# The second layer's attention output product as three fp32r passes, its weights split inside the attention

## The diff under test

The output product takes three passes over high and low fp32r parts. ScalarE writes the weights' high part and VectorE the low part, one slot at a time, after the units 10, 15, 20 and 25 of the attention (VectorE two units later). The attention's columns are split instead of copied, into x_high by ScalarE and x_low by VectorE. Each of the four weight slots now takes a second ring slot beside it, for the parts. `out_product_split`, `weight_high`, `weight_low`, `split_tiles` and `cols_low` are already in use in other stages.

```diff
@@ -62,6 +62,7 @@
 HC = 256
 HY_SLOTS = 5
 SW_HQ, SW_HKV, SW_HD, SW_WINDOW = 16, 4, 64, 128
+SW_SPLIT_UNITS = (10, 15, 20, 25)
 E_N, E_FF, CAP = 16, 1024, 2 * S // 16
 
 RING = 12
@@ -225,7 +226,7 @@
 
 
 HIGH_STAGES = ("x_cols", "ffn_norm0", "da_cols", "mix_norm0", "xa_cols0", "xa_norm0", "ffn_norm1", "mix_norm1", "xa_cols1",
-               "xa_norm1", "mod_norm0")
+               "xa_norm1", "mod_norm0", "sw_cols")
 
 ADA_QUADS = 2 * NMOD * D // SLOT
 
@@ -355,7 +356,7 @@
     ada(5)()
     plan.add("sw_att", tiles=3 * NT * SW_HQ, units=NT * SW_HQ)
     plan.add("sw_cols", tiles=4)
-    plan.add("sw_out", loads=4, acc=1)
+    plan.add("sw_out", loads=8, splits=4, acc=1)
     norm("moe_norm1")
     plan_moe(plan, 1)
     plan.add("last_norm", rows=NT, norms=NT)
@@ -841,7 +842,7 @@
             load_ada(4)
             load_rows_out(plan["sw_q"].loads, io["sw_w_in"], 3)
             load_ada(5)
-            load_rows_out(plan["sw_out"].loads, io["sw_w_out"], 2)
+            load_rows_out(plan["sw_out"].loads, io["sw_w_out"], 2, 2)
             experts(1)
             for j in range(NT):
                 sp.wait_ge(rows_ready, plan["last_norm"].rows + j + 1)
@@ -1728,8 +1729,7 @@
             attention("sw_att", SW_HQ, sw_scores, lambda k, h: sw_v[:, k, (h // 4) * SW_HD:(h // 4 + 1) * SW_HD], SW_HD,
                       lambda j: 4, probs=sw_probs, turned_p=sw_turned)
             out_to_cols("sw_cols", "sw_att", SW_HQ)
-            all_read(plan["sw_cols"].tiles)
-            out_product("sw_out")
+            out_product_split("sw_out", "sw_cols")
             normed_to_cols("moe_norm1", h_main)
             experts(1)
 
@@ -1811,7 +1811,7 @@
                 for j in range(NT):
                     cols_from_rows(plan[stage].tiles + 2 * j, j * P)
 
-            def attention(stage, heads, exps, key_tiles, turned_p=turned_p):
+            def attention(stage, heads, exps, key_tiles, turned_p=turned_p, between={}):
                 units = NT * heads
                 order = attention_order(units)
                 at = plan[stage]
@@ -1825,6 +1825,8 @@
                     if v < units:
                         act.wait_ge(low_ready, at.units + v + 1)
                         exps(v, at.tiles + order["s", v])
+                        if v in between:
+                            between[v]()
 
             def da_exps(u, t):
                 w = (u // DA_H + 1) * P
@@ -2153,8 +2155,10 @@
             for g in range(2):
                 copy_tile(t + 4 + g, sw_k_cols[:, g, :], work[:, (t + g) % 4, :])
             ada_out(5)
-            attention("sw_att", SW_HQ, sw_exps, lambda j: 4, turned_p=sw_turned)
-            rows_to_cols("sw_cols")
+            attention("sw_att", SW_HQ, sw_exps, lambda j: 4, turned_p=sw_turned,
+                      between={u: (lambda k=k: weight_high("sw_out", k)) for k, u in enumerate(SW_SPLIT_UNITS)})
+            for j in range(NT):
+                split_tiles(plan["sw_cols"].tiles + 2 * j, j)
             norm("moe_norm1")
             experts(1)
             for j in range(NT):
@@ -2397,13 +2401,15 @@
                 returned[0] += rows
                 dve.wait_ge(rows_used, returned[0])
 
-            def attention(stage, heads, begin, weigh, width, weighed=False):
+            def attention(stage, heads, begin, weigh, width, weighed=False, between={}):
                 units = NT * heads
                 order = attention_order(units)
                 at = plan[stage]
                 for v in range(units + 3):
                     if v < units:
                         begin(v, at.tiles + order["s", v], v // heads, v % heads)
+                        if v - 2 in between:
+                            between[v - 2]()
                     if 0 <= v - 1 < units:
                         read_out(dve, at.tiles + order["s", v - 1])
                         weigh(v - 1)
@@ -3008,7 +3014,10 @@
                 step.settle()
                 step(nc.vector.reciprocal(sh, sh))
 
-            attention("sw_att", SW_HQ, sw_begin, sw_weigh, SW_HD)
+            attention("sw_att", SW_HQ, sw_begin, sw_weigh, SW_HD,
+                      between={u: (lambda k=k: weight_low("sw_out", k)) for k, u in enumerate(SW_SPLIT_UNITS)})
+            for j in range(NT):
+                cols_low(plan["sw_cols"].tiles + 2 * j, j)
             mod_norm("moe_norm1", [0], mix=add_product(lambda s: "sw_out", scr(4096, D)), dst=lambda i: h_main[:, i, :])
             experts(1)
             mod_norm("last_norm", [0], last=True)
```

## What the kernel has to compute

```python
def block_attention(xs):
    q_b, k_b, v_b, m_b = xs
    s_ctx = jnp.einsum('bqgrd,bkgd->bgrqk', q_b, k_c).astype(F32) * scale
    s_loc = jnp.einsum('bqgrd,bkgd->bgrqk', q_b, k_b).astype(F32) * scale
    s_loc = jnp.where(m_b, s_loc, NEG_INF)
    p = sink_softmax(jnp.concatenate([s_ctx, s_loc], axis=-1), sink).astype(v_b.dtype)
    return (jnp.einsum('bgrqk,bkgd->bqgrd', p[..., :n_ctx], v_c)
            + jnp.einsum('bgrqk,bkgd->bqgrd', p[..., n_ctx:], v_b))
...
y_lat = o_l.swapaxes(0, 1).reshape(B, L, SW_HQ * SW_HD) @ w_out      # the product that changes
...
lat = lat + mod_l[2] * y_l
h_l = rms_norm(lat, norm2_w[layer]) * (1.0 + mod_l[4]) + mod_l[3]
lat = lat + mod_l[5] * expert_choice_ffn(h_l, moe_router[layer], moe_w_gate[layer],
                                         moe_w_up[layer], moe_w_down[layer])
```

## Baseline

| what | before |
|---|---|
| median of three runs | 2728.52 us |
| the profiled execution's own time | 2730.94 us |
| its span in the trace | 2728.9 us |
| TensorE (PE) busy | 2488.3 us, 91% |
| VectorE (DVE) busy | 1454.5 us, 53% |
| ScalarE (ACT) busy | 497.9 us, 18% |
| HBM read | 708.69 MB, mean 261 GB/s |
| chain that ended last, in_moe_up loads | 16% of the span |

### One profiled run, no edit

The page is one execution under the profiler, slowest core; times in us unless marked ns, Lnnn a source line. Parts: engine busy times, 40 slices in busy tenths (PEclk is TensorE's granted clock), DMA queues, the critical chain, the costliest instruction groups (busy, mean ns, idle before and its releaser), DMA issues. The chain is left out here.

```text
span 2728.9 us, 37076 instructions
## 1 busy us (share of the span) xinstructions
PE 2488.3 (91%) x14566; PEld 1708.9 (63%) x14566; DVE 1454.5 (53%) x2390; ACT 497.9 (18%) x942; POOL 122.1 (4%) x134
## 2 busy tenths in 40 slices
PE   7999999999999998998999799999999987777777
PEld 6997777999899588997676333333334863333333
DVE  6768554876876568767888623222234442112113
ACT  0004424100100131003331111111110631111111
POOL 1000000000000000003221100000000000000000
PEclk9999999999999998998999889999999998888898
DMA  7557642555556655561224899999996437999997
GB/s 252 185 215 280 245 147 93 182 185 200 170 186 212 251 172 179 185 204 58 62 62 162 336 398 422 422 422 422 422 420 263 171 115 324 422 422 422 422 422 308
DMA packets 234146, 712.30 MB, mean 261 GB/s; under 512 B 12645, under 2 KB 134517, under 8 KB 178624
## 3 DMA queue, kind: packets, MB, share of 16 engines
q1 hardware_dynamic: 223328, 676.37, 64.4%
q0 software_dynamic: 9856, 32.16, 3.3%
q10 hardware_dynamic: 864, 2.40, 0.2%
HBM read 708.69 MB, written 2.20 MB: 261 GB/s over the span
## 5 line engine op out<-in xcount | busy, mean ns | idle before, releaser
L859 PE MATMUL work<-ring,scratch 128*64 128x512 f32 (+1 forms) x3008 | 551.7, 636 | 107.6 <-DMA ring<-in_moe_up 69.8
L859 PE MATMUL work<-rows_h_parts,ring_parts 128*128 128x256 f32 x3072 | 550.5, 285 | 20.0 <-DVE ring_parts L2193 10.6
L859 PEld LDWEIGHTS work<-rows_h_parts,ring_parts 128*128 128x128 f32 x3072 | 477.1, 194 | 24.5 <-issue 10.3
L859 PEld LDWEIGHTS work<-ring,scratch 128*64 128x64 f32 (+1 forms) x3008 | 145.9, 126 | 489.0 <-issue 283.4
L859 PE MATMUL work<-cols_x_parts,ring_parts 128*128 128x256 f32 x1536 | 414.3, 285 | 0.0
L2193 DVE TENSOR_TENSOR ring_parts<-ring,ring_parts 128x2048 fp32r<-128x2048 f32 x132 | 302.6, 2292 | 4.5
L859 PEld LDWEIGHTS work<-cols_x_parts,ring_parts 128*128 128x128 f32 x1536 | 287.2, 194 | 1.5
L859 PE MATMUL acc<-ring_parts,rows_h_parts 128*128 128x512 f32 x896 | 264.3, 391 | 0.0
L2751 DVE COPY scratch<-work 128x512 f32<-128x512 f32 x32 | 22.1, 692 | 367.6 <-PE work L859 367.6
L859 PE MATMUL work<-scratch 128*128 128x256 f32 (+4 forms) x1040 | 198.8, 379 | 6.5 <-issue 4.2
L859 PEld LDWEIGHTS acc<-ring_parts,rows_h_parts 128*128 128x128 f32 x896 | 165.1, 188 | 33.2 <-issue 1.0
(11 more groups left out here) (309 smaller groups left out, 2934.6 us busy)
## 6 DMA issues: line engine op xcount, KB each, us to landing
ring<-in_moe_down SPq DMA_DIRECT2D x128, 1024.0 KB, 25.9
ring<-in_moe_up SPq DMA_DIRECT2D x127, 1024.0 KB, 26.4
ring<-in_moe_gate SPq DMA_DIRECT2D x121, 1024.0 KB, 25.1
ring<-in_ffn_w_in SPq DMA_DIRECT2D x88, 1024.0 KB, 6.6
ring<-in_ada_w SPq DMA_DIRECT2D x48, 1024.0 KB, 11.6
ring<-in_ffn_w_out SPq DMA_DIRECT2D x44, 1024.0 KB, 6.3
ring<-in_xa_wkv SPq DMA_DIRECT2D x16, 1024.0 KB, 6.8
ring<-in_da_w_qkv SPq DMA_DIRECT2D x12, 1024.0 KB, 6.5
```

Source lines behind the costliest of these rows:

```text
L859: ins = nc.tensor.matmul(o, lhsT, rhs, start=start, stop=stop, **kw)
```

## Expected

TensorE in attention and output product, then norm and router, then expert weights' DMA were taken to bound the kernel in turn. Stalls of 8.6 us minus a 6.2 us gain made +2.4 us: 2731 us, range 2722 to 2737.

## Measured

About level: a run takes 0.17% less time than it did.

The kernel takes 2725.56 us after the change (median of 12 runs, 2721.9 to 2727.8) against 2729.11 before (12 runs, 2725.01 to 2735.63). The ratio is 0.9983, with a 95% interval of 0.9975 to 0.9991: faster by 4.6 us (2.5 to 6.8).

A forecast was written before the change was run, and what follows sets the result against it.

The forecast's parts named there:

- the end of the product moves the end of the kernel nearly one for one: From attention to kernel end: expert weights' DMA resumes when the first expert frees ring slots, so product-end shifts carry through.
- The product's gain: Output product after the attention: three fp32r passes save 5.0 us, no late start saves 1.15; about 6.2 us in all.
- The stalls of the splits: Inside the attention: each ScalarE copy stalls TensorE 0.85 us, each VectorE subtraction about 1.3; four of each, 8.6 us.
- The other case that was named: In the attention: the four tiles of results absorb the splits' stalls instead, giving 2722 us; no separate chance given.
- claim about order: In the attention: the subtraction comes two units after the copy and so apart, each stalling TensorE: about 1.3 and 0.85 us.
- The lateness: In the attention: a copy makes the next exponent 1.0 us late, a subtraction makes the next peak 1.4 late.
- The fear that eight expert loads behind the product would delay the first expert: After the output product: eight loads wait instead of four; if they delay the first expert by two loads more, 2737 us.

## Looking back

### Why the prediction was wrong

Predicted were 2731 us and no difference that matters (+2.4 us); measured was a gain of 4.6 us (2.5 to 6.8), 0.9983 of the time before, which is small but clear of the noise and goes the other way. The main cause of the gain is the output product: in three fp32r passes it takes 22.04 us instead of 27.70 and starts 1.24 us sooner behind the last transposes, 6.9 us in all. With only a quarter of the weight split left inside the attention, so that nothing stalls there, the kernel took 0.9972 (0.9961 to 0.9982) of the time before. Of these 6.9 us the full splits cost 3.6.

- That the end of the product moves the end of the kernel nearly one for one was right. With the splits alone and the f32 product kept, the attention grew by 3.62 us and the kernel took 1.0014 (1.0004 to 1.0024), 3.8 us more. In all five changed kernels the shift of the product's end that the trace shows lies within the interval of the measured one.
- The product's gain, said to be 6.2 us, was right in kind and 0.7 too small. The new product was put at 22.7 us, six times a row of 3.79 us for 16 instructions of the same product in the cross attention. But each row of that product ends after the next one has started: from that row's start to the next is 3.62 us (1001.23 to 1004.85), and the whole of it took 22.05 us already in the trace before (997.48 to 1019.53).
- The stalls of the splits were the step that failed. Predicted were 0.85 us for ScalarE's copy of a weight slot and about 1.3 for VectorE's subtraction, 8.6 us for four slots. Measured were 0.55 and 0.35, 3.6 us for four. This error of 5.0 us, with the 0.7 us of the product, is what turned a gain into no difference. The other case that was named, in which the four PSUM tiles of results absorb the stalls and the time is 2722 us, did not come either: 3.6 us remained.
- One part of the error, 4 x 0.49 = 2.0 us, is a wrong claim about order, that the subtraction comes two units behind the copy "and so apart" from it. The attention goes in units of 2.42 us, and ScalarE's copy after unit u delays the exponent of unit u+1. That exponent frees the PSUM tile into which TensorE writes its next transposes (those of unit u), right behind the scores of unit u+2. VectorE takes the peak of just these scores and then subtracts. So TensorE loses its 0.49 us between these scores and the next ones, VectorE has that much longer until the next peak is due, and that much of the subtraction is free. With the subtraction two units later it cost 0.84 us instead of 0.35, the attention grew by 2.7 us more (0.7 of it because the copies then stood one unit behind a subtraction), and no gain clear of the noise was left (0.9995, 0.9986 to 1.0004).
- The other part, 3.0 us, is size: the copy alone costs 0.55 us, not 0.85, and the subtraction alone 0.84, not 1.3. The lateness was added up from durations placed end to end; in the trace the short instructions behind the long one start up to 0.1 us before the one ahead of them ends, and after the subtraction the next peak starts only 0.37 us later, with the three short instructions between them overlapping.
- The fear that eight expert loads behind the product would delay the first expert did not come true: the DMA was idle again for about 2 us before the first expert freed slots, against 10 us before. What a product that ends still earlier, or more loads behind it, would do was not tried.

### What to carry to other kernels

When side engines get extra work inside a loop that one engine bounds, follow each delay through the buffers to the step in which the bounding engine waits for it. Where two delays arrive in the same step, the wait for the first gives the second that much time for nothing: a copy and a subtraction cost 0.90 us a slot here, where alone they cost 0.55 and 0.84, and the same subtraction two units later left 0.6 of the 3.3 us gained up to the end of the product. Pieces shorter than the idle time of their engine in a unit (0.62 and 0.68 us against about 0.9) cost nothing here, where 1.9 and 2.3 us cost 0.9 a pair; whether sixteen such pieces in place of four large pairs keep that was not tried. An idle engine is not a free one: with GpSimd making the same parts the attention took 82.23 us, against 79.71 with ScalarE and VectorE. And a row of the timeline can overlap the next one: what a group costs is the distance from its start to the next start.

### What the runs showed of the hardware

While GpSimd subtracted two SBUF tiles of 128x2048 (4.5 us), a VectorE addition of 128x1 from two SBUF tiles took 3.45 us instead of 0.15 and ended with it, and VectorE's reductions from PSUM kept their 0.68 us. The Trainium skill, "SBUF — State Buffer", section "Who interferes with whom", says that a VectorE instruction with two SBUF inputs contends with a GpSimd instruction that reads SBUF, and that the port pair they share is an exclusive lock; the trace agrees, 3.45 us against 0.15.

The f32 product takes 27.70 us for 32 matmuls of 128x512 (the trace counts two records for each), 0.866 each, and the fp32r product 22.04 us for 96, 0.230 each, both at a granted clock of 1.00: 3.8 to 1, so that three passes save a fifth. The Trainium skill, "FP8 and Floating Point Precision", section "TensorE Precision Notes", says that true FP32 takes four passes through the array; the 3.8 to 1 of these rows is near that.
